# ScalarE instead of VectorE copies the turned weights of the neighbourhood and differential heads out of PSUM

**Profile.** The page is one execution under the profiler, slowest core; times in us unless marked ns, Lnnn a source line. Parts: engine busy times, 40 slices in busy tenths (PEclk is TensorE's granted clock), DMA queues, the critical chain, the costliest instruction groups (busy, mean ns, idle before and its releaser), DMA issues.

```text
span 1178.5 us, 18397 instructions
## 1 busy us (share of the span) xinstructions
PE 1102.6 (94%) x6804; PEld 792.3 (67%) x6804; DVE 576.6 (49%) x1065; ACT 363.9 (31%) x702; POOL 111.0 (9%) x92
## 2 busy tenths in 40 slices
PE   4999999999979999999979999999999799999996
PEld 4988888888975444444559978888889754444443
DVE  3478877454444322332254788774444452322333
ACT  4444453342450111111144554532324501111112
POOL 2042220000000000000013122300000000000000
PEclk9999999999989999999989999999999899999998
DMA  9693233325696999999767632333246959999991
GB/s 307 193 353 145 92 134 133 108 72 194 253 376 245 428 425 427 427 429 426 267 220 211 211 131 87 141 143 108 72 175 244 401 220 429 427 427 429 428 426 53
DMA packets 82017, 306.98 MB, mean 260 GB/s; under 512 B 22560, under 2 KB 32864, under 8 KB 69120
## 3 DMA queue, kind: packets, MB, share of 16 engines
q1 hardware_dynamic: 80640, 303.31, 65.8%
q0 software_dynamic: 992, 1.35, 0.6%
q10 hardware_dynamic: 288, 1.05, 0.2%
HBM read 305.27 MB, written 2.95 MB: 262 GB/s over the span
## 4 chain that ended last, share of the span: by engine, by line
PE 75%; DVE 10%; issue 5%; ACT 4%; SPq 3%; DMA 2%; DVEq 1%; ACTq 0%
PE bank L708 21%; PE bank L938 19%; PE bank L966 10%; PE bank L914 6%; PE bank L848 5%; PE bank L869 3%; SPq L477 2%; DMA copies<-in_na_rpb 2%; PE bank L764 1%; PE bank L980 1%; PE bank L874 1%; ACT w_hi L1058 1%; DVE zone_t L1426 1%; PE bank L935 1%; PE bank L982 1%
## 5 line engine op out<-in xcount | busy, mean ns | idle before, releaser
L1296 DVE TENSOR_TENSOR w_lo<-ring,w_hi 128x1024 fp32r<-128x1024 f32 x148 | 183.7, 1257 | 181.4 <-ACT w_hi L1058 180.4
L708 PE MATMUL bank<-xn_hi,w_hi 128*128 128x256 f32 x832 | 211.1, 291 | 7.5 <-DVE xn_lo L1316 7.5
L1058 ACT ACTIVATE w_hi<-ring 128x1024 fp32r<-128x1024 f32 x148 | 154.1, 1057 | 184.4 <-PE bank L708 153.2
L708 PE MATMUL bank<-xn_lo,w_hi 128*128 128x256 f32 x832 | 206.2, 285 | 0.0
L938 PE MATMUL bank<-ring,zone_p 128*64 128x512 f32 x640 | 183.6, 593 | 0.0
L708 PEld LDWEIGHTS bank<-xn_hi,w_hi 128*128 128x128 f32 x832 | 160.9, 193 | 15.4 <-DVE xn_lo L1316 8.3
L708 PEld LDWEIGHTS bank<-xn_lo,w_hi 128*128 128x128 f32 x832 | 161.1, 194 | 0.2
L938 PE MATMUL bank<-early,zone_p 128*64 128x512 f32 x384 | 126.8, 594 | 1.9 <-DVE zone_p L1545 1.9
L938 PEld LDWEIGHTS bank<-ring,zone_p 128*64 128x64 f32 x640 | 57.2, 137 | 89.3 <-issue 89.3
L708 PE MATMUL bank<-xn_hi,w_lo 128*128 128x256 f32 x832 | 116.8, 283 | 0.0
L708 PEld LDWEIGHTS bank<-xn_hi,w_lo 128*128 128x128 f32 x832 | 107.5, 192 | 0.0
(11 more groups left out here) (230 smaller groups left out, 1570.6 us busy)
## 6 DMA issues: line engine op xcount, KB each, us to landing
ring<-in_w SPq DMA_DIRECT2D x62, 2048.0 KB, 18.2
early<-in_w SPq DMA_DIRECT2D x37, 2048.0 KB, 18.1
ring<-in_w_in SPq DMA_DIRECT2D x32, 2048.0 KB, 9.0
ring<-in_w_o SPq DMA_DIRECT2D x8, 1024.0 KB, 8.6
ring<-in_w_pa SPq DMA_DIRECT2D x2, 2048.0 KB, 7.6
ring<-in_w_pb SPq DMA_DIRECT2D x2, 2048.0 KB, 8.6
zone_b<-copies SPq DMA_DIRECT2D x48, 64.0 KB, 2.8
ring<-in_w_pc SPq DMA_DIRECT2D x2, 1024.0 KB, 4.7
```

The costliest lines, as they stand in the source:

```text
L708: last = pe.matmul(o, lhs, rhs, start=(first and k == ks[0] and w is w_h and x_ is xn_hi3), stop=(done and low == 1 and k == ks[-1]))
L1058: nc.scalar.activation(part_of(w_hi, n, half), weights_of(n, half), ACT.Copy).then_inc(S["hi_s"], 1)
L1296: V.tensor_tensor(part_of(w_lo, n, half), weights_of(n, half), part_of(w_hi, n, half).bitcast(F32), ALU.subtract).then_inc(S["lo_v"], 1)
```

**Old kernel.**

| | before |
|---|---|
| median of the runs | 1176.35 us |
| the profiled execution: time, span of its profile | 1180.16 us, 1178.5 us |
| TensorE matmul busy | 1102.6 us (94%) |
| VectorE busy | 576.6 us (49%) |
| ScalarE busy | 363.9 us (31%) |
| chain that ended last, by engine | TensorE 75%, VectorE 10%, ScalarE 4% |
| copies of the turned weights (L1426) | 48 of 128x512, on VectorE |

**Computes.**

```python
def hybrid_mixer(xn, w_in, ...):                      # xn: 256 tokens x 1024, float32
    proj = xn @ w_in                                  # all q, k, v and gates in one projection
    ya = neighbourhood_attention(...)                 # A: 8 heads of 64
    yb = differential_attention(...)                  # B: 4 heads, each two softmax maps
    yc = dilated_mixture(...)                         # C: 3 groups of 4 heads
    merged = sigmoid(ga) * (ya @ w_pa) + sigmoid(gb) * (yb @ w_pb) + sigmoid(gc) * (yc @ w_pc)
    return merged @ w_o
# one head of A:   p = softmax(q @ k.T * scale + bias);  o = p @ v
# one head of B:   a = softmax(q1 @ k1.T * scale) - lam * softmax(q2 @ k2.T * scale);  o = a @ v
```

**Change tried.** The copy of a turn moves from VectorE's program to ScalarE's for the branches A and B; the branch C stays on VectorE. In ScalarE's program it stands at the same step of the list, with the same waits.

```diff
--- before.py
+++ after.py
@@ -1156,6 +1156,15 @@
                                     last = nc.scalar.activation(prob[:, s, tt, :], o[:, tt * T:tt * T + T], ACT.Exp,
                                                                 bias=bias, scale=SCALE, accum_out=acc)
                             last.then_inc(S["exp_s"], 1)
+                    elif kind == "turn" and br in "AB":
+                        act.wait_ge(S["turn_pe"], l * N_TURN + turn_no(br, n) + 1)
+                        if br == "A" and n >= 4:
+                            act.wait_ge(S["pv_pe"], l * 10 + (n - 4) // 2 + 1)
+                        elif br == "B":
+                            act.wait_ge(S["pv_pe"], l * 10 + 4)
+                        nc.scalar.activation(probT[n % 4].rearrange("p k t -> p (k t)"),
+                                             bank[4 + n % 2 if br == "A" else 5][:, :],
+                                             ACT.Copy).then_inc(S["turn_v"], 1)
                     elif kind == "pv":
                         act.wait_ge(S["pv_pe"], l * 10 + pv_no(br, n) + 1)
                         if br == "A":
@@ -1410,19 +1419,13 @@
                                         last = V.tensor_scalar(prob[:, g, tt, :], prob[:, g, tt, :],
                                                                rin[:, m % 4, tt:tt + 1], None, ALU.mult)
                                     last.then_inc(S["prob_v"], 1)
-                    elif kind == "turn":
-                        for part in range(C_GROUPS if br == "C" else 1):
+                    elif kind == "turn" and br == "C":
+                        for part in range(C_GROUPS):
                             no = turn_no(br, n, part)
-                            o = {"A": bank[4 + n % 2], "B": bank[5], "C": bank[5 + part % 2]}[br]
-                            s = 3 * (n % 2) + part if br == "C" else n % 4
+                            o = bank[5 + part % 2]
+                            s = 3 * (n % 2) + part
                             dve.wait_ge(S["turn_pe"], l * N_TURN + no + 1)
-
-                            if br == "A" and n >= 4:
-                                dve.wait_ge(S["pv_pe"], l * 10 + (n - 4) // 2 + 1)
-                            elif br == "B":
-                                dve.wait_ge(S["pv_pe"], l * 10 + 4)
-                            elif br == "C":
-                                dve.wait_ge(S["pv_pe"], l * 10 + 8 + n // 2)
+                            dve.wait_ge(S["pv_pe"], l * 10 + 8 + n // 2)
                             V.tensor_copy(probT[s].rearrange("p k t -> p (k t)"), o[:, :]).then_inc(S["turn_v"], 1)
                     elif kind == "inv":
                         for m in (2 * n, 2 * n + 1):
```

**After the run.** The edit saved 0.53% of the run time.

| | before | after |
|---|---|---|
| median of five runs | 1176.82 us | 1171.17 us |
| ratio after to before, 95% interval | | 0.9947, 0.9933 to 0.9962 |
| the profiled execution: time, span | 1180.16, 1178.5 us | 1169.23, 1167.5 us |
| VectorE, ScalarE busy | 576.6, 363.9 us | 566.5, 376.0 us |
| chain that ended last | TensorE 75%, VectorE 10% | TensorE 83%, VectorE 8% |

The change makes the kernel 5.65 us faster; 1170.4 us had been predicted. Differences of the two traces are therefore read stretch by stretch.

A forecast was written before the change was run, and what follows sets the result against it. The prediction took a loop of TensorE and VectorE as the bound in the neighbourhood and differential heads. Gains of 2.4 and 3.6 us, together about 6 us, gave 1170.4 us, range 1166.0 to 1175.2 us.

The forecast's parts named there:

- VectorE as the bound: Neighbourhood and differential heads: VectorE works almost without a gap, each copy of 0.57 to 0.68 us just before the next maxima.
- What could come back: TensorE's waits for scaled weights, both layers: 8.3 us in differential and 3.6 us in neighbourhood heads, at most 11.9 us.
- The differential heads: Copies of three turns a layer precede the next head's softmax: 3 x 2 x 0.6 us = 3.6 us come off.
- The neighbourhood heads: Six or more copies a layer shorten VectorE's chain by more than the wait there; 2.4 of 3.6 us counted.
- The deduction of 0.2 us a step: Neighbourhood heads: about 0.2 us a step taken off the gain where ScalarE's copy sits between two exponentials.
- ScalarE's room: ScalarE can take the copies: it idles up to 5.1 us for the differential heads' maxima, and nothing there is delayed.
- The way to 1181 us: ScalarE's copy delays the second exponential and softmax: 0.6 us on some eight steps, about 5 us; slower by over 0.2%: 0.09.
- The copy's length: A copy of that size out of a bank takes about 0.58 us on ScalarE.
- Does the gain reach the end?: Behind the mixer everything, including the experts' weight stream, starts from buffers the mixer frees, so the gain should reach the end.
- the 6 us of the sum: Both layers: 3.6 us from the differential and 2.4 us from the neighbourhood heads, together about 6 us.
- the two terms: The gains counted over both layers: 3.6 us in the differential heads and 2.4 us in the neighbourhood heads.

**Why the prediction was right.**

The main cause of the 5.65 us is VectorE's time. With ScalarE making all 24 copies, and an equally long reduction that nobody reads put into VectorE's program in their places, the kernel took 1177.79 us, against 1177.97 us for the kernel before in the same session: the whole gain was gone. Each copy of some 0.6 us stood on VectorE ahead of the next head's maxima, and TensorE waited for the weights that came out of them before it could turn (transpose) them.

Point by point:

- *VectorE as the bound.* The prediction said that VectorE works almost without a gap in both kinds of heads. From the first turn to the last of the first layer it was busy 27.2 of 29.4 us in the neighbourhood heads and 25.0 of 29.4 us in the differential heads; the waits that the trace names there were all for ScalarE's exponentials (1.3 and 3.7 us). So the differential heads run in a loop over both engines, and the copy stood in it.
- *What could come back.* The prediction took TensorE's waits for scaled weights, 8.3 us in the differential and 3.6 us in the neighbourhood heads, as the most that could come back. They fell by 7.9 of 11.9 us. But 2.2 of the 3.6 us lay at the first head of the first layer, ahead of which no copy stands, behind a transfer for which ScalarE waited 6.5 us before and 3.7 us after. The prediction left the first differential head out for this reason, and not the first neighbourhood head.
- *The differential heads.* Predicted were 3 x 2 x 0.6 = 3.6 us, and nothing at the first head, which has no copy ahead of it. The waits fell by 4.3 us, and with these heads' copies alone on ScalarE by 3.4 us. The first head's wait stayed (1.25 and 1.18 us). But it was not 0.6 us a turn: in the first layer the second turn gained 0.07, the third 0.98 and the fourth 1.01 us. The sum held because two errors met; what is known of their cause is under the last heading.
- *The neighbourhood heads.* Predicted were 2.4 of the 3.6 us. Of the waits that a copy could have caused, 1.4 us in the trace of before, all went, so that the term was too large for that trace. With the differential heads' copies alone on ScalarE, and without the low clock that before had in the first layer, these waits were 3.0 us. So the size lies between the two, but it was taken from a wait of which the larger part was something else. With the neighbourhood heads' copies alone on ScalarE no matmul waited for their weights any more, and the chain ran over TensorE alone in steps of 9.0 us. The deduction of 0.2 us a step for ScalarE's copy between two exponentials is there: the second exponential started 0.2 us after its maxima were ready, VectorE's idle time for it rose from 0.44 to 0.58 us, and TensorE did not feel it.
- *ScalarE's room.* Right for one copy: even with every copy made twice the kernel took 1170.27 us. The way to 1181 us, in which that copy delays the softmax, showed only at twice its price, and only in part: the first layer's neighbourhood and differential heads took 1.1 us longer than with one copy, with ScalarE's copies on the chain.
- *The copy's length.* Predicted about 0.58 us on ScalarE; the 24 copies took 590 ns in the mean, against 682 ns on VectorE. By the Trainium skill, VectorE: DVE Perf Modes, section The TRN2 errata, such a copy is 120 + 512 cycles at 0.96 GHz on VectorE and 172 + 512 at 1.2 GHz on ScalarE; that makes an estimate of 0.66 and 0.57 us, and the trace agrees to 4%.
- *Does the gain reach the end?* Right: the expert stage to the end took 238.8 us before and 238.6 us after.

The total came out 0.77 us from the forecast, but part of that is luck. Behind the first head the waits fell by 5.7 us, close to the 6 us of the sum and to the 5.65 us of the medians (4.5 to 7.9 us by the interval), but the two terms were off in opposite ways: 4.3 us instead of 3.6, and 1.4 instead of 2.4. The 10.93 us between the profiled executions are larger because that of before held the wait of 2.2 us and, after it, an estimated 1.8 us of loss at a granted clock of 0.83. Together they are 4.0 us, near the 3.34 us by which it lay above its median; the timed runs have no trace that could show whether they lacked both. In the profiled runs, stretches that the change does not touch differ by 1 to 2 us from run to run.

**What to carry to other kernels.**

An engine that is busy half the time over the span, as VectorE with 49%, can be the bound of a stage: look at its timeline there, and at what stands in its program ahead of the work that another engine waits for. Moving such a piece to an engine that idles in that stage gained here what the waiting engine waited, not the length of the piece, and no more than until that engine itself was the bound, 9.0 us a step of TensorE. A total of waits is not yet what can come back: see where each lies, as 2.2 of the 3.6 us here lay ahead of the first copy. Whether it is the time given back or the new place that pays is told apart by putting an idle piece of the same length back.

**What the runs showed that was not expected.**

**A tiny VectorE instruction ends when GpSimd's does.** The scaling of two maxima per partition, 128x2 (L1374, in the kernel after L1383), took from 0.17 to 1.19 us. VectorE's timeline of before (start us, us, instruction):

```profile
126.71 0.20 DVE L1374 TENSOR_SCALAR sm<-sm 128x2 f32<-128x2 f32 x1
...
136.26 1.19 DVE L1374 TENSOR_SCALAR sm<-sm 128x2 f32<-128x2 f32 x1
...
138.08 0.17 DVE L1374 TENSOR_SCALAR sm<-sm 128x2 f32<-128x2 f32 x1
```

GpSimd's timeline of before:

```profile
125.59 1.30 POOL L615 TENSOR_TENSOR zone_c<-zone_c,cf 128x512 f32<-128x512 f32 x1 [7.88 <-DVE zone_c L1346]
...
136.14 1.29 POOL L612 TENSOR_TENSOR zone_q<-zone_s,cf 128x512 f32<-128x512 f32 x1
```

The same of after, VectorE and then GpSimd:

```profile
122.63 0.79 DVE L1383 TENSOR_SCALAR sm<-sm 128x2 f32<-128x2 f32 x1
...
132.10 0.54 DVE L1383 TENSOR_SCALAR sm<-sm 128x2 f32<-128x2 f32 x1
...
133.27 0.63 DVE L1383 TENSOR_SCALAR sm<-sm 128x2 f32<-128x2 f32 x1
```

```profile
122.11 1.29 POOL L615 TENSOR_TENSOR zone_c<-zone_c,cf 128x512 f32<-128x512 f32 x1 [7.80 <-DVE zone_c L1355]
...
130.98 1.64 POOL L615 TENSOR_TENSOR zone_q<-zone_q,cf 128x512 f32<-128x512 f32 x1 [6.33 <-DVE zone_q L1355]
132.58 1.30 POOL L612 TENSOR_TENSOR zone_q<-zone_s,cf 128x512 f32<-128x512 f32 x1
```

Where it takes longer than 0.17 us here, it ends 0.02 us after GpSimd's rotary multiplication: at 126.91 against 126.89, 137.45 against 137.43, 123.42 against 123.40, 132.64 against 132.62, and 133.90 against 133.88 us.

This would explain the uneven gain of the differential heads. At the second turn the 0.6 us that VectorE saved turned into a longer hold (0.20 became 0.79 us). At the third the first scaling of the head came clear of GpSimd's next instruction, and its time fell from 1.19 to 0.54 us; the second scaling now ended with that next instruction (0.17 became 0.63 us), but only two of the four exponentials come behind it. From VectorE's shuffle (L1346, then L1355) to the reciprocal behind the exponentials (L1394, then L1403) the second turn's head took 4.55 us before and 4.47 us after, the third's 5.81 and 4.84 us; the gains, 0.08 and 0.97 us, are those of TensorE's waits.

The Trainium skill, SBUF — State Buffer, section Who interferes with whom, says that VectorE in a two-port mode, which a tensor_scalar can enter, and GpSimd share a pair of ports, and that the one that issues first keeps the other out for its whole instruction; the ends above agree with it. No run here moved GpSimd's work, so the link rests on these times alone. The scaling of A's weights became longer too: its 32 instructions of 128x256 went from 373 to 436 ns in the mean; no run here tells why.

**The same work at two clocks.** C and the output took 182.2 to 183.9 us in the six traces. In a window of 30 us at the output product (TensorE busy 28.1 us in before and in the kernels with one branch moved), the granted clock was 0.94 in both layers of before and 1.00, that is 2.4 GHz, in both layers of the kernels with one branch moved; 210 and 220 matmuls of the trace fall into it, and the stretch was 183.5 us and 182.3 us. In the kernel after it was 1.00 in the first layer and 0.94 in the second (182.8 and 183.9 us). With the load put back it was 0.94 (183.8 us), with every copy made twice 1.00 (182.2 us). Whether the change moves it isn't settled; that it stood at either level in kernels with all copies on ScalarE speaks against it.
